# Rounded three-pass latent products, head work at fixed odd and even steps, and row-tile lows shared between GpSimd and VectorE

### Which function is being tuned?

```python
h = _rmsnorm(x, attn_norm[l])
z = h @ w_in[l]
zq, zk, zv, zgate, zg, zcq, zckv, zkpe = jnp.split(z, split_pts, axis=-1)
...
gate_logit = (zgate @ w_gate_up[l] + b_gate[l]).astype(jnp.float32)
log_a = jnp.maximum(jax.nn.log_sigmoid(gate_logit) / GLA_GATE_NORMALIZER, GLA_LOG_GATE_MIN)
...
q = (_rmsnorm(zcq, q_a_norm[l]) @ w_uq[l]).reshape(b_, s_, MLA_HEADS, MLA_NOPE + MLA_ROPE)
kv = (_rmsnorm(zckv, kv_a_norm[l]) @ w_ukv[l]).reshape(b_, s_, MLA_HEADS, MLA_NOPE + MLA_V)
...
o_mla = _chunk_causal_attention(q, k, v)
x = x + jnp.concatenate([o_gla, o_mla], axis=-1) @ w_out[l]
h = _rmsnorm(x, mlp_norm[l])
x = x + jnp.square(jax.nn.relu(h @ w_up[l])) @ w_down[l]
```

### What was edited?

The latent products are split into high and low parts and run as three rounded passes: ScalarE rounds the latents and both weight matrices, VectorE makes their lows. The latent blocks start at steps 7, 9, ..., 21, so that products fall on odd steps and transposes on even ones, with the head transposes five steps after the start. VectorE makes the lows of row tiles 2 and 3 of the input projection's later column groups. The gate's log-sigmoid is computed from a logit bounded below, and its scans move from steps 14 and 15 to 27 and 28. The weight w_ukv is loaded after the last row tile of the next group, and the rotary angles are made a step later. In the MLP norm, GpSimd makes each root before the fourth low of the tile two before it.

```diff
-        m_cT = at("m_cT", [P, 3, P], 156 * KB)
+        m_uq_lo = at("m_uq_lo", [P, QR // P, MH * DQK], 146 * KB, F32R)
+        m_ukv_lo = at("m_ukv_lo", [P, MH * (NOPE + MV)], 152 * KB, F32R)
+        m_uq_hi = at("m_uq_hi", [P, QR // P, MH * DQK], 106 * KB, F32R)
+        m_ukv_hi = at("m_ukv_hi", [P, MH * (NOPE + MV)], 112 * KB, F32R)
+        c_hi = at("c_hi", [P, 3, P], 156 * KB, F32R)
+        c_lo = [at(f"c_lo{n}", [P, P], offset * KB // 2, F32R) for n, offset in enumerate((233, 239, 315))]
...
+        def low_by_vector(n):
+
+
+            return KT <= n < KT * IN_GROUPS and n % KT in (2, 3)
+
+        def low_made(n):
+
+            of_vector = sum(low_by_vector(m) for m in range(n + 1))
+            return (wlo_done2, of_vector) if low_by_vector(n) else (wlo_done, n + 1 - of_vector)
...
-        START = [6, 8, 11, 13, 16, 18, 20, 22]
+        START = [7 + 2 * b for b in range(NB)]
         LATENT_SUMS, LATENTS, LATENTS_T, HEADS, HEAD_SUMS, HEAD_NORMS = -1, 0, 1, 2, 3, 4
-        HEADS_T_AT = [at_step + (6 if b < NB // 2 else 5) for b, at_step in enumerate(START)]
+        HEADS_T_AT = [at_step + 5 for at_step in START]
...
-        GATE_T, LOGITS = NB + 1, NB + 3
+        GATE_T, LOGITS, GATE_SUMS = NB, NB + 2, 3 * NB + 3
...
+                    if q == 0:
+                        sp.dma_start(m_ukv[:, :], w_ukv[0]).then_inc(mla_w_in, 16)
...
-                            in_low_part(q + 1, k)
+                            if not low_by_vector(KT * (q + 1) + k):
+                                in_low_part(q + 1, k)
...
+                if pos >= 2 and late(pos - 2):
+                    t_low(pos - 2, range(3))
                 pool.wait_ge(ssq_ready, NB + pos + 1)
                 rsqrt(rstd[:, 1, pos:pos + 1], ssq[:, 1, pos:pos + 1], D, rstd_ready)
-                if pos >= 1 and late(pos - 1):
-                    t_low(pos - 1, range(3 if pos == NB - 1 else 4))
+                if pos >= 2 and late(pos - 2):
+                    t_low(pos - 2, (3,))
+            t_low(NB - 2, range(3))
...
-            t_low(NB - 1, (1, 2))
             up_low(0, P5)
-            t_low(NB - 1, (3,))
+            t_low(NB - 1, (1, 2, 3))
...
-                        last = copy(m_cT[:, i, :], ps[:, 3, i * P:(i + 1) * P], ga[:, i:i + 1])
+                        last = copy(c_hi[:, i, :], ps[:, 3, i * P:(i + 1) * P], ga[:, i:i + 1])
...
-                    step(act.activation(g_cum[:, :, :], g_log[:, :, :], ACT.Abs))
...
+            act.wait_ge(mla_w_in, 32)
+            copy(m_uq_hi[:, :, :], m_uq[:, :, :]).then_inc(mla_hi, 1)
+            copy(m_ukv_hi[:, :], m_ukv[:, :]).then_inc(mla_hi, 1)
...
+                if n == 2:
+                    t_high(NB - 1, (3,))
...
+                    if b == 6:
+
+                        dve.wait_ge(cum_ready, GT)
...
-                step(stt(g_log[:, t, :], g_log[:, t, :], 0.0, g_cum[:, t, :], ALU.min, ALU.subtract))
-                step(dve.tensor_scalar(g_log[:, t, :], g_log[:, t, :], 1.0 / GATE_NORM, LOG_GATE_MIN, ALU.mult, ALU.max))
+                step(dve.tensor_scalar(g_cum[:, t, :], g_cum[:, t, :], -1.0 / GATE_NORM, LOG_GATE_MIN, ALU.mult, ALU.max))
...
-                if s - 3 - LOGITS in range(GT):
-                    gate_sums(s - 3 - LOGITS)
+                        dve.tensor_scalar(g_cum[:, t, i * W:(i + 1) * W], ps[:, 4 + n, :], bg[:, t:t + 1], LEAST_LOGIT,
+                                          ALU.add, ALU.max).then_inc(logit_out, 1)
+                if s - GATE_SUMS in range(GT):
+                    gate_sums(s - GATE_SUMS)
+                b = prep(s, LATENTS_T)
+                if b is not None:
+                    dve.wait_ge(cT_out, b + 1)
+                    for i in range(3):
+                        last = stt(c_lo[i][:, :], ps[:, 3, i * P:(i + 1) * P], ga[:, i:i + 1], c_hi[:, i, :].bitcast(F32),
+                                   ALU.mult, ALU.subtract)
+                    last.then_inc(clo_done, 1)
...
+            def in_low_parts(q):
+
+                for k in range(KT):
+                    n = KT * q + k
+                    if low_by_vector(n):
+                        dve.wait_ge(whi_done, n + 1)
+                        dve.tensor_tensor(wi_lo[:, n % SLICES, :], raw[:, k % RING, :], wi_hi[:, n % SLICES, :].bitcast(F32),
+                                          ALU.subtract).then_inc(wlo_done2, 1)
...
+                if b == NB - 1:
+                    in_low_parts(1)
...
-                    rotary_angles()
+                    dve.wait_ge(mla_hi, 1)
+                    dve.tensor_tensor(m_uq_lo[:, :, :], m_uq[:, :, :], m_uq_hi[:, :, :].bitcast(F32), ALU.subtract)
+                    dve.wait_ge(mla_hi, 2)
+                    dve.tensor_tensor(m_ukv_lo[:, :], m_ukv[:, :], m_ukv_hi[:, :].bitcast(F32), ALU.subtract).then_inc(mla_lo, 1)
...
+                if s % NB == NB - 1:
+                    in_low_parts(s // NB + 1)
                 tile_out(s)
                 behind(s)
+                if s == NB:
+                    rotary_angles()
...
                     if b == 0:
-                        pe.wait_ge(mla_w_in, 32)
-                        pe.wait_ge(alo_done, 2 * NB)
-                        pe.wait_ge(ssq_ready, NB)
+                        pe.wait_ge(mla_lo, 1)
+                        pe.wait_ge(gateT_out, 2)
                     elif b == 1:
-                        pe.wait_ge(gateT_out, 2)
+                        pe.wait_ge(logit_out, 2 * GT)
                     else:
                         pe.wait_ge(kT_out, b - 1)
-                    pe.wait_ge(cT_out, b + 1)
+                    pe.wait_ge(clo_done, b + 1)
                     for j in range(2):
+                        cols = slice(4 * j * DQK, 4 * (j + 1) * DQK)
                         for i in range(QR // P):
-                            mm(ps[:, 4 + j, 0:4 * DQK], m_cT[:, i, :], m_uq[:, i, 4 * j * DQK:4 * (j + 1) * DQK],
-                               i == 0, i == QR // P - 1)
+                            split_product(ps[:, 4 + j, 0:4 * DQK], c_hi[:, i, :], c_lo[i][:, :], m_uq_hi[:, i, cols],
+                                          m_uq_lo[:, i, cols], i == 0, i == QR // P - 1)
                     for j in range(2):
-                        last = mm(ps[:, 6 + j, :], m_cT[:, 2, :], m_ukv[:, j * W:(j + 1) * W], True, True)
+                        cols = slice(j * W, (j + 1) * W)
+                        last = split_product(ps[:, 6 + j, :], c_hi[:, 2, :], c_lo[2][:, :], m_ukv_hi[:, cols],
+                                             m_ukv_lo[:, cols], True, True)
```

More of the change, by code:

```diff
@@ L80 @@
 ROUND = 12582912.0
+LEAST_LOGIT = GATE_NORM * LOG_GATE_MIN - 1.0
 PI_SAFE = 3.1415925
@@ L119, in layer @@
         g_cum = at("g_cum", [P, GT, T], 120 * KB)
-        g_log = at("g_log", [P, GT, T], 104 * KB)
-        zgateT = at("zgateT", [GR, T], 112 * KB)
+        zgateT = at("zgateT", [GR, T], 124 * KB)
         ones = at("ones", [P, P], 116 * KB)
@@ L253, in layer @@
         const_ready, pool_step, dve_step, act_step = sem("const_ready"), sem("pool_step"), sem("dve_step"), sem("act_step")
-        whi_done, wlo_done = sem("whi_done"), sem("wlo_done")
+        whi_done, wlo_done, wlo_done2 = sem("whi_done"), sem("wlo_done"), sem("wlo_done2")
+        mla_hi, mla_lo, clo_done = sem("mla_hi"), sem("mla_lo"), sem("clo_done")
         ssq_ready, rstd_ready, xn_ready = sem("ssq_ready"), sem("rstd_ready"), sem("xn_ready")
@@ L285, in layer @@
         x2_stored = [sem(f"x2_stored{n}") for n in range(NB // 2)]
-        up_in = [sem(f"up_in{n}") for n in range(4)]
+        w_landed = [sem(f"w_landed{n}") for n in range(4)]
         sums_ready, uhi_done, ulo_done, part_ready = sem("sums_ready"), sem("uhi_done"), sem("ulo_done"), sem("part_ready")
@@ L292, in layer @@
         keep_stored, pairs_ready = [sem(f"keep_stored{n}") for n in range(2)], sem("pairs_ready")
-        s1_in, l_in, r_in = ([sem(f"{name}{n}") for n in range(4)] for name in ("s1_in", "l_in", "r_in"))
+        s1_in, l_in = ([sem(f"{name}{n}") for n in range(4)] for name in ("s1_in", "l_in"))
         d_sum, dlhi_done, drhi_done, dllo_done, drlo_done = (sem(name) for name in
@@ L348, in up_buffer @@
             buffer = (0, 2, 3, 1)[n % 4]
-            return up_raw[buffer], up_in[buffer], 16 * (n // 4 + 1)
+            return up_raw[buffer], w_landed[buffer], 16 * (n // 4 + 1)
         def up_source(g, product):
@@ L391, in right_landed @@
             n = RIGHT_STEPS.index(t)
-            return r_in[n % 4], 16 * sum(raw_right(u) for u in RIGHT_STEPS[n % 4:n + 1:4])
+            return w_landed[n % 4], 16 * (2 * UG // 4 + sum(raw_right(u) for u in RIGHT_STEPS[n % 4:n + 1:4]))
         def left_source(t):
@@ L493, in piece @@
                 if not (isinstance(q, int) and q == 0 and k < RING):
-                    sp.wait_ge(wlo_done, KT * q + k - RING + 1)
+                    sp.wait_ge(*low_made(KT * q + k - RING))
```

(34 more changed lines are left out.)

### What did one profiled run look like?

How to read it: one execution, slowest core, us unless ns; L and a number is a source line. 1 busy time by engine, 2 the same in 40 slices (tenths; PEclk the granted TensorE clock), 3 DMA queues, 4 the chain that set the end, 5 groups by cost and what they waited for, 6 DMA issues and landing times.

```text
span 1158.1 us, 15248 instructions
## 1 busy us (share of the span) xinstructions
PE 1126.1 (97%) x5582; PEld 899.3 (78%) x5582; DVE 786.6 (68%) x1092; ACT 468.7 (40%) x891; POOL 529.6 (46%) x429
## 2 busy tenths in 40 slices
PE   5999999999999999999999999999999999999998
PEld 5977677776766768887788888888887888888887
DVE  5575776637777772157488755775798888988863
ACT  5343544315565562056423223322434344344341
POOL 2352442514344363235844444444536565564562
PEclk9998999999999999999999999999999999999999
DMA  7332242372212114323334334331589784466642
GB/s 244 88 110 64 81 149 81 91 224 63 74 33 60 51 38 153 120 92 128 108 112 161 110 127 143 112 109 72 200 288 340 257 296 147 131 188 216 203 120 89
DMA packets 98346, 158.42 MB, mean 137 GB/s; under 512 B 9248, under 2 KB 38960, under 8 KB 98272
## 3 DMA queue, kind: packets, MB, share of 16 engines
q1 hardware_dynamic: 96720, 152.53, 40.0%
q10 hardware_dynamic: 1008, 3.67, 0.9%
q0 software_dynamic: 544, 1.24, 0.6%
HBM read 115.46 MB, written 41.94 MB: 136 GB/s over the span
## 4 chain that ended last, share of the span: by engine, by line
PE 83%; DVE 9%; issue 3%; POOL 2%; ACT 1%; DMA 1%; SPq 0%; ACTq 0%; DVEq 0%; POOLq 0%
PE ps L1808 78%; PE ps L2043 2%; PE ps L1880 1%; DVE g_cum L1375 1%; DVE t_all L1580 1%; DVE t_new L1580 1%; DVE dr_lo L1580 1%; POOL wi_lo L753 1%; DMA gain<-in_attn_norm_dram 1%; DMA up_raw<-in_w_up_dram 1%; PE ps L1823 0%; PE ps L1945 0%; DVE stage L1580 0%; DVE m_qk L1349 0%; DVE m_nm L1525 0%
## 5 line engine op out<-in xcount | busy, mean ns | idle before, releaser
L1808 PE MATMUL ps<-dr_hi,dl_hi 128*128 128x512 f32 x448 | 174.5, 390 | 1.6 <-DVE dr_lo L1580 1.6
L1808 PE MATMUL ps<-dr_hi,dl_lo 128*128 128x512 f32 x448 | 174.3, 389 | 0.0
L1808 PE MATMUL ps<-dr_lo,dl_hi 128*128 128x512 f32 x448 | 174.3, 389 | 0.0
L882 POOL TENSOR_TENSOR ua_lo<-up_raw,ua_hi 128x1024 fp32r<-128x1024 f32 x46 | 116.8, 2541 | 118.3 <-ACT ua_hi L918 118.3
L904 POOL TENSOR_TENSOR dl_lo<-l_raw,dl_hi 128x512 fp32r<-128x512 f32 x64 | 101.5, 1610 | 70.2 <-ACT dl_hi L918 69.8
L1808 PE MATMUL ps<-wi_hi,a_hi 128*128 128x512 f32 (+1 forms) x256 | 105.9, 414 | 5.3 <-POOL wi_lo L753 3.8
L1808 PE MATMUL ps<-a_hi,ua_hi 128*128 128x512 f32 x256 | 99.9, 390 | 2.0 <-ACT u_two L918 1.8
L904 POOL TENSOR_TENSOR dl_lo<-s_all,dl_hi 128x512 fp32r<-128x512 f32 x48 | 75.0, 1582 | 58.4 <-ACT dl_hi L918 57.7
L1808 PEld LDWEIGHTS ps<-dr_hi,dl_hi 128*128 128x128 f32 x448 | 84.1, 188 | 20.3 <-issue 2.8
L1808 PE MATMUL ps<-a_lo,ua_hi 128*128 128x512 f32 x256 | 99.6, 389 | 0.0
L1808 PE MATMUL ps<-a_hi,ua_lo 128*128 128x512 f32 x256 | 99.6, 389 | 0.0
(11 more groups left out here) (218 smaller groups left out, 2422.9 us busy)
## 6 DMA issues: line engine op xcount, KB each, us to landing
r_raw<-in_w_down_dram SPq DMA_DIRECT2D x144, 256.0 KB, 3.4
hidden<-stage SPq DMA_DIRECT2D x72, 256.0 KB, 2.1
up_raw<-in_w_up_dram SPq DMA_DIRECT2D x16, 1024.0 KB, 5.5
l_raw<-hidden SPq DMA_DIRECT2D x64, 256.0 KB, 3.3
raw<-in_w_in_dram SPq DMA_DIRECT2D x24, 256.0 KB, 3.0
z_gla<-z_stage SPq DMA_DIRECT2D x16, 256.0 KB, 2.0
raw<-in_w_out_dram SPq DMA_DIRECT2D x16, 256.0 KB, 6.7
xs<-in_x_dram SPq DMA_DIRECT2D x8, 512.0 KB, 7.2
```

The costliest lines, as they stand in the source:

```text
L882: pool.tensor_tensor(ua_lo[n % UP_RING][:, :, :], up_source(g, product), ua_hi[n % UP_RING][:, :, :].bitcast(F32), ALU.subtract).then_inc( ...
L1808: return pe.matmul(dst, lhsT, rhs, start=start, stop=stop, skip_group_check=onto)
```

### How fast was the old version?

| what | value |
|---|---|
| time, median of 3 runs | 1158.19 us (1156.92 to 1158.93) |
| profiled execution | 1160.03 us, span 1158.1 us |
| TensorE (PE) busy | 1126.1 us (97%) |
| VectorE (DVE), ScalarE (ACT), GpSimd (POOL) busy | 786.6, 468.7, 529.6 us |
| PE busy from 60 to 260 us | 194.0 of 200 us |
| DVE busy in the four stretches of 50 us from 60 to 260 us | 31.4, 40.2, 32.1, 22.6 us |

### What did the forecast say?

TensorE was taken to bound the kernel where the change acts, busy 194.0 of the 200 us from 60 to 260 us. Savings of 6 + 4 + 2 = 12 us took 1158.2 to 1146 us, range 1141 to 1153.

### Faster or slower?

New time over old: 0.9965, so close to no change.

The changed kernel takes 1154.57 us (median of 8 runs, 1152.41 to 1155.94) against 1158.55 us before (8 runs, 1156.92 to 1159.57): ratio 0.9965, 95% interval 0.9955 to 0.9976, so 4.0 us faster. That is a third of the forecast 12 us, and above the forecast range of 1141 to 1153 us. The profiled execution took 1154.61 us with a span of 1152.7 us, 5.4 us under the span of before.

What follows compares the result with a forecast made beforehand.

Steps and rivals of the forecast that it cites:

- Rounded latent products: Latent blocks beside the projection: three rounded passes replace float32 products, saving 0.75 us a block, 6 us over eight blocks.
- Waits at the turns: Between the projection's column groups: TensorE waits 5.9 us for wi_lo, m_qk and zm; 4 us expected back.
- The MLP norm: Before the MLP: root first returns 2 of the 2.5 us wait for xn; the 2.0 us around u_two mostly stays.
- The rival: Head transposes, one step after norms: 2 us wait at each of eight turns, 16 us lost, about 1162 us; slower 0.04.

### Why was the prediction right on the direction and wrong on the size?

**Main cause of the measured outcome.** TensorE's waits at the turns between the projection's column groups grew where they were forecast to shrink, and behind them its granted clock fell, for which the forecast had no term. TensorE's idle time from 60 to 260 us rose from 6.0 to 8.7 us in the traces. The clock loss, (1 - mean granted clock) x span, is 6.8 us a run after (8 runs) and 2.0 us before (23 runs): without it the change is worth 9.5 us, and 4.8 us go back through it. In the changed kernel's trace 5.1 of 6.9 us are lost behind the second and the third turn, where the clock falls to 0.50 (1.2 of 2.4 GHz); the first of these falls comes in a stretch, 134 to 138 us, in which TensorE is busy about half the time (0.96 and 1.16 of 2 us). With idle products put into the gaps at the turns, and nothing else changed, the kernel ran 2.7 us faster, at 1152.97 us, and its clock loss was 2.5 us. The Trainium skill, "TensorE: Matmul & The Clock Gate", section "HAM oscillation — how this bites in real kernels", says that waits between groups of products can throttle the clock again and again. This trace agrees, with 0.50 behind two turns; the page tells of waits for a DMA that are longer than the products between them, while here no single wait ahead of the fall at the second turn was over 0.97 us.

**Rounded latent products: right.** The forecast was 6 us from three rounded passes in place of float32. Two steps of the projection with one latent block fell from 15.26 to 14.42 us, which makes 6.7 us over eight blocks. With the float32 products put back the kernel took 1157.74 us, and in the mean, with the clock loss taken off, 6.0 us more than the changed kernel.

**Waits at the turns: wrong, and the step that failed first.** The forecast was that 4 of 5.9 us would come back, as VectorE's new work lay in slack. TensorE's idle time there rose by 2.7 us instead, so this term missed by 6.7 us. VectorE's busy share was no measure of slack, because in the new schedule head norms run on steps 15 and 23, the last ahead of the second and the third turn, where GpSimd makes the lows, with the head transposes one step behind. On step 15 a block's norms stood before too, but behind the gate scans: they began at 141.0 us, when the lows were nearly done. With the scans moved away, which the forecast counted as a gain, they begin at 128.9 us, beside the lows. The two engines then slow each other. The timelines of GpSimd and VectorE (start us, length us, engine, line, what) of the changed kernel at the third turn, and of the kernel before, where a block's norms were over before the lows began:

```profile
200.60 7.76 POOL L774 TENSOR_TENSOR wi_lo<-raw,wi_hi 128x512 fp32r<-128x512 f32 x4 [0.73 <-ACT wi_hi L942]
...
202.43 2.85 DVE L1377 TENSOR_TENSOR m_qk<-m_qk,h_rs 128x1536 f32<-128x1536 f32 x1
...
205.31 3.86 DVE L1382 TENSOR_TENSOR m_qk<-m_qk,gqk 128x768 f32<-128x768 f32 x2
```

```profile
194.50 1.75 DVE L1349 TENSOR_TENSOR m_qk<-m_qk,h_rs 128x1536 f32<-128x1536 f32 x1
196.28 1.83 DVE L1354 TENSOR_TENSOR m_qk<-m_qk,gqk 128x768 f32<-128x768 f32 x2
...
202.96 7.97 POOL L753 TENSOR_TENSOR wi_lo<-raw,wi_hi 128x512 fp32r<-128x512 f32 x6 [10.26 <-ACT wi_hi L918]
```

A low takes 1.94 us instead of 1.33, the multiplication by the root 2.85 us instead of 1.75, and the two by the gains 3.86 us instead of 1.83. With all lows left to GpSimd the changed kernel took 1153.27 us, not clear of the 1154.57 us with VectorE's lows, and six lows took 11.84 us at this turn against 7.97 us in the kernel before. With the norm multiplications of these two blocks left out the kernel took 1144.73 us, 9.8 us less than the changed kernel by the ratios to the kernel before; TensorE's waits from 120 to 240 us fell from 6.8 to 2.1 us and the clock loss from 6.8 to 2.0 us. So these norms, where they stand, cost both the waits and the clock. How much of that is the mutual slowing and how much the norms' own length stays open. Moving the norms one step off the turns did not take the waits away: the kernel took 1151.62 us with 8.6 us of idle time, as the second turn's wait moved to the head transposes, and its gain was in the clock loss, 3.6 us. The Trainium skill, "SBUF — State Buffer", section "SBUF: two separate sides", says that VectorE with two inputs from that memory and GpSimd take turns on a shared pair of ports, each for a whole instruction; the longer durations here agree, 1.94 against 1.33 us on GpSimd and 2.85 against 1.75 us on VectorE.

The first turn failed in another way. VectorE's two lows there stood behind its rotary set-up, the loads of the next two row tiles were issued at 61.1 and 61.7 us instead of 57.6 and 58.9, and TensorE waited 1.8 us where it had not waited before. With all lows left to GpSimd these loads were issued at 58.2 and 59.4 us, and that wait was gone (0.5 us for another tile was left).

**The MLP norm: near on one wait, wrong on the other.** The forecast was 2 of the 2.5 us that TensorE waited for the norm's output (xn), with the 2.0 us around u_two, ahead of the first MLP products, staying. The first fell by 1.5 us, to 1.0; the second went altogether, so 3.5 us came back. With GpSimd's and ScalarE's old order put back both waits returned, 5.0 us in all, and the kernel took 1160.43 us, 5.5 us more than the changed kernel by the ratios, 4.8 us with the clock loss taken off. Which of the moves in that order ended the second wait was not tried alone.

**The clock: a missing term.** The sum had none. The page before gave a hint: one of its 40 slices showed the clock at 8 tenths.

**The rival.** The strongest case for a slower kernel was that TensorE would wait 2 us ahead of the head transposes of each of the eight blocks, as their norms stand only one step before them: 1162 us. Only three such waits appeared, 3.3 us together. The rival named the right chain but not the place.

**The account of the traces.** The spans differ by 5.4 us. The products give 6.7, all idle time 0.6 (32.0 to 31.4 us, span less TensorE's busy time), the clock takes 3.5 (3.4 to 6.9): 3.8 us. The other 1.6 us are not assigned. Part of them may be that (1 - clock) x length also counts a low clock while TensorE is idle: weighted by its busy share, I estimate from the same stretches, the changed trace loses 6.3 us. Of the clock's part, 1.7 us fell in the MLP and not at the turns (below).

### What carries over to other kernels?

Before moving VectorE work to a step, look in the trace at what GpSimd does in that step, and price both at their durations in company (here 1.9 us against 1.3 for a low, and 2.9 against 1.75 for a norm multiplication), not at their share of busy time. A wait of TensorE costs its length and can also cost what the clock loses behind it: here the waits at the turns lost nothing that way before and 5.1 us after. So compare (1 - mean clock) x span over many runs of both kernels, and judge a change with that term apart.

### What did the runs show of the hardware beyond that?

The clock also fell with no gap at all. In the kernel before, TensorE was busy in every stretch, but from 91.6 to 95.8 us it ran the gate's eight 16-row float32 products. Before they were over the clock fell, and it came back after 100 us (columns: length; busy time and count of PE, PEld, DVE, ACT and POOL; granted clock; DMA share; GB/s):

```profile
94.00:96.00 2.00, 2.00 (x4) 0.41 (x4) 1.20 (x3) 0.00 (x0) 0.00 (x0) 0.64 0.00 0
96.00:98.00 2.00, 2.00 (x5) 1.61 (x6) 2.00 (x2) 0.00 (x0) 0.00 (x0) 0.50 0.00 0
98.00:100.00 2.00, 2.00 (x6) 1.52 (x6) 0.31 (x1) 0.00 (x0) 1.51 (x2) 0.50 0.00 0
100.00:102.00 2.00, 2.00 (x8) 1.58 (x7) 0.00 (x0) 0.00 (x0) 1.60 (x1) 0.65 0.00 0
```

In the profiled run of the changed kernel the same products, at 84.0 us, were not followed by a fall; in that with the gaps filled they were, from 88 us. So this part varies from kernel to kernel. That these products are the reason is not shown, as no run changed them.

A gap, too, was not followed by a fall each time. Both kernels wait 1.4 us for the same tile (dr_lo) in the MLP. In the changed kernel the clock fell behind it, in the kernel before it did not, the changed kernel first:

```profile
864.00:866.00 2.00, 0.75 (x3) 0.48 (x3) 2.00 (x4) 1.41 (x3) 0.23 (x1) 1.00 0.93 322
866.00:868.00 2.00, 1.73 (x6) 1.26 (x6) 1.97 (x3) 0.90 (x2) 2.00 (x2) 0.78 0.85 259
868.00:870.00 2.00, 2.00 (x6) 1.52 (x6) 1.70 (x2) 1.15 (x2) 1.89 (x2) 0.50 0.69 219
```

```profile
870.00:872.00 2.00, 1.28 (x5) 0.48 (x3) 2.00 (x3) 0.07 (x1) 1.34 (x1) 1.00 0.61 215
872.00:874.00 2.00, 1.09 (x4) 0.67 (x5) 1.96 (x4) 1.95 (x4) 0.84 (x1) 1.00 0.89 288
874.00:876.00 2.00, 2.00 (x9) 1.61 (x10) 2.00 (x2) 0.85 (x3) 2.00 (x2) 1.00 0.84 254
```

So a gap of this kind can cost clock, and one trace does not tell whether it will.

The company of VectorE and GpSimd need not cost both sides. At the second turn of the kernel before, VectorE's eight gate scans beside GpSimd's lows took 0.98 us each, against 0.33 us for the eight just before, while the lows stayed at 1.36 us each.

The mean clock goes with most of the scatter of the kernel before: its 23 runs took 1157.1 to 1157.4 us at a mean clock of 1.000, 1158.1 to 1159.0 us at 0.999 and 1159.9 to 1160.9 us at 0.997. Where in these runs it fell is not known, as only one run has a trace.
